# Full weight units of a decoder layer moved as two transfers of half their columns

**Trace summary.** One profiled execution on the slowest core, in us unless ns is written; L12 is line 12 of the kernel. 1 busy time (PEld: TensorE's weight loads), 2 busy tenths in 40 slices (PEclk: granted clock), 3 DMA queues, 4 the chain that ended last, 5 costly groups with the idle time before them and its releaser, 6 DMA issues.

```text
span 229.0 us, 3947 instructions; the slowest of 8 cores (226.7 to 229.0 us)
## 1 busy us (share of the span) xinstructions
PE 216.1 (94%) x1651; PEld 157.1 (69%) x1651; DVE 118.8 (52%) x197; ACT 78.9 (34%) x155; POOL 25.0 (11%) x38
## 2 busy tenths in 40 slices
PE   8899899999999999999999999999999999977673
PEld 8799689997886234478697966875666666844451
DVE  2477856978744496986975245233245531800001
ACT  4567358029220573299804131322101001000002
POOL 1101006994000170000000000000000000000000
PEclk9999999999999999999999999999999999999998
DMA  6999999999999999999999999999999999999931
GB/s 146 277 325 331 331 347 334 336 348 336 345 333 332 329 336 352 331 345 313 329 332 351 342 336 349 326 345 349 341 341 333 332 356 326 323 315 343 341 128 48
DMA packets 11970, 72.79 MB, mean 318 GB/s; under 512 B 1456, under 2 KB 1968, under 8 KB 4272
## 3 DMA queue, kind: packets, MB, share of 16 engines
q1 hardware_dynamic: 11664, 72.36, 94.3%
q10 hardware_dynamic: 288, 0.18, 0.3%
HBM read 72.27 MB, written 0.26 MB: 317 GB/s over the span
## 4 chain that ended last, share of the span: by engine, by line
PE 69%; DMA 18%; DVE 5%; ACT 3%; SPq 2%; issue 1%; DVEq 0%; ACTq 0%
DMA w_raw<-stream 18%; PE ps L783 15%; PE ps L389 8%; PE ps L411 8%; PE ps L390 8%; PE ps L391 8%; PE ps L422 6%; PE ps L659 2%; PE ps L629 1%; DVE x_sq L1104 1%; PE ps L453 1%; DVE probs L1239 1%; ACT probs L935 1%; PE ps L685 1%; PE ps L638 1%
## 5 line engine op out<-in xcount | busy, mean ns | idle before, releaser
L783 PE MATMUL ps<-w_raw,h_f 128*64 128x256 f32 (+1 forms) x384 | 39.0, 362 | 0.0
L783 PEld LDWEIGHTS ps<-w_raw,h_f 128*64 128x64 f32 x384 | 26.1, 137 | 11.9 <-issue 0.5
L810 PE MATMUL ps<-w_raw,f_t 128*64 128x256 f32 x176 | 21.0, 383 | 6.1 <-DMA w_raw<-stream 6.0
L1097 DVE TENSOR_TENSOR w_lo<-w_raw,w_hi 128x336 fp32r<-128x336 f32 (+4 forms) x22 | 21.8, 993 | 6.1 <-ACT w_hi L867 5.6
L867 ACT ACTIVATE w_hi<-w_raw 128x336 fp32r<-128x336 f32 (+4 forms) x22 | 18.8, 869 | 11.5 <-PE ps L391 8.6
L810 PEld LDWEIGHTS ps<-w_raw,f_t 128*64 128x64 f32 x176 | 13.2, 136 | 13.2 <-issue 8.7
L389 PE MATMUL ps<-w_hi,h_hi 128*128 128x336 f32 x60 | 19.4, 324 | 0.8 <-DVE w_lo L1097 0.8
L391 PE MATMUL ps<-w_hi,h_lo 128*128 128x336 f32 x60 | 19.0, 317 | 0.0
L390 PE MATMUL ps<-w_lo,h_hi 128*128 128x336 f32 x60 | 18.9, 316 | 0.0
L411 PE MATMUL ps<-w_raw,h_own 128*64 128x512 f32 (+1 forms) x96 | 18.5, 527 | 0.0
L1361 DVE TENSOR_TENSOR y_t<-ps,gain_row 128x256 f32<-128x256 f32 x2 | 0.8, 425 | 25.0 <-ACT act_row L1044 25.0
(11 more groups left out here) (240 smaller groups left out, 386.5 us busy)
## 6 DMA issues: line engine op xcount, KB each, us to landing
w_raw<-stream SPq DMA_DIRECT2D x59, 1024.0 KB, 21.7
w_raw<-stream SPq DMA_DIRECT2D x3, 672.0 KB, 17.4
x_t<-x SPq DMA_DIRECT2D x3, 512.0 KB, 11.4
w_raw<-stream SPq DMA_DIRECT2D x2, 768.0 KB, 19.0
w_raw<-stream SPq DMA_DIRECT2D x3, 512.0 KB, 29.9
mem_t<-mem SPq DMA_DIRECT2D x1, 1024.0 KB, 25.4
w_raw<-stream SPq DMA_DIRECT2D x3, 256.0 KB, 24.0
x_t<-x SPq DMA_DIRECT2D x2, 256.0 KB, 3.9
```

The costliest lines, as they stand in the source:

```text
L783: last = pe.matmul(ps[b % 2][side * OWN:(side + 1) * OWN, 256 * m:256 * m + n], h_f[:, k, :], w[:, c:c + n], start=k == 0 and m == 0, stop ...
L810: return pe.matmul(ps[5 + part][side * OWN:(side + 1) * OWN, 0:256], f_t[:, first + kk, :], w_raw[SLOT[u]][:, c:c + 256], start=False, sto ...
L1097: dve.tensor_tensor(w_lo[SLOT[u]][:, part], w_raw[SLOT[u]][:, part], fl(w_hi[HI_SLOT[s]][:, v_hi(4 * s + piece) if s < 2 else part]), ALU. ...
```

**Starting point.**

| | before |
|---|---|
| median of 3 runs | 231.1 us |
| the profiled execution's own time | 230.78 us |
| its span, slowest core (all cores) | 229.0 us (226.7 to 229.0) |
| TensorE matmul busy | 216.1 us, 94% |
| VectorE busy, ScalarE busy | 118.8 us, 78.9 us |
| read and written by DMA | 72.79 MB, mean 318 GB/s |
| DMA packets | 11970 |
| weight transfers of 1024 KB | 59, median 21.7 us from issue to landing |

**Task.**

```python
h = rms_norm(x, g_mix)
c_q, c_kv, k_r, sb_q, sb_k, sb_v, gate_a, gate_b = split(h @ w_in)
o_a = latent_attention(c_q, c_kv, k_r, w_uq, w_ukv)
o_b = stick_breaking_attention(sb_q, sb_k, sb_v)
merged = sigmoid(gate_a + b0) * (o_a @ w_a_proj) + sigmoid(gate_b + b1) * (o_b @ w_b_proj)
x = x + merged @ w_o
x = x + cross_attention(rms_norm(x, g_x) @ w_xq, rms_norm(mem, g_mem) @ w_xkv) @ w_xo
hf = rms_norm(x, g_ffn)
x = x + (silu(hf @ w_gate) * (hf @ w_up)) @ w_down
return rms_norm(x, g_final)
```

**Patch.** Every unit of 2048 columns from the first `vb` unit on, but for the last two, is moved as two transfers, each with 1024 columns of all 128 partitions. On the host each half is laid out contiguously, so a row of a transfer is 4 KB where it was 8 KB. Both halves add 16 to the semaphore of their slot, and the count that the users wait for is raised to match. This concerns 58 units. Order, slots and waits stay as they were.

```diff
-TURN = [SLOT[:u + 1].count(SLOT[u]) for u in range(U_END)]
+HALF = 1024
+PARTS = [2 if U_VB <= u < U_END - 2 and UNITS[u][1] == 2 * HALF else 1 for u in range(U_END)]
+TURN = [sum(PARTS[v] for v in range(u + 1) if SLOT[v] == SLOT[u]) for u in range(U_END)]
...
-                sp_q.dma_start(w_raw[SLOT[u]][:, 0:c], stream[OFFS[u]:OFFS[u + 1]].rearrange("(p c) -> p c", p=P)).then_inc(raw_in[SLOT[u]], 16)
+                n = c // PARTS[u]
+                for a in range(0, c, n):
+                    part = stream[OFFS[u] + P * a:OFFS[u] + P * (a + n)]
+                    sp_q.dma_start(w_raw[SLOT[u]][:, a:a + n], part.rearrange("(p c) -> p c", p=P)).then_inc(raw_in[SLOT[u]], 16)
...
-    stream = cat([u.reshape(-1) for u in pieces + units[U_VB:-2] + [units[u][:, a:b] for u in (-2, -1) for a, b in LAST_CUTS[u]]])
+    pieces += [half for u, n in zip(units[U_VB:-2], PARTS[U_VB:-2]) for half in _np.split(u, n, 1)]
+    stream = cat([u.reshape(-1) for u in pieces + [units[u][:, a:b] for u in (-2, -1) for a, b in LAST_CUTS[u]]])
```

**After the run.** Change in run time: +1.6%.

| | before | after |
|---|---|---|
| median | 231.09 us (230.91 to 231.68) | 234.84 us (234.08 to 236.13) |
| ratio | | 1.0162, 95% interval 1.0128 to 1.0196 |
| span of the profiled execution, by core | 226.7 to 229.0 us | 230.5 to 233.0 us |
| DMA packets | 11970 | 20322 |
| rate from 40 to 200 us, the eight cores | 336 to 338 GB/s | 328 to 330 GB/s |

The change costs 3.75 us, 1.6%. In some executions, of either kernel, a few cores are granted a lower TensorE clock; ratios, ranges and the medians of the experiments leave those executions out unless it is said otherwise, and of a profile with such cores only cores at a clock of 0.98 or more are read, where it has any.

The account below looks back on a forecast made before the run. The prediction took the kernel to be bound by its weight stream, with the DMA engines always busy. Issues and queue counted 0, shorter rows 1.1 us: 231.1 + 1.1 = 232.2 us, with 8 in 10 for 229.8 to 236.0.

Parts of the forecast that it names:

- the two windows that the size was read from: Weight stream: 322 and 318 GB/s at 12 to 18 us, 336 at 214 to 217 us, both compared with 341.
- That only the rate can move the end: End of kernel: set by bytes over rate; the change moves no byte and removes no wait.
- The prediction's 3.5 us: After the last transfer that sets the end lands: about 3.5 us of work follow it.
- That the issues and the queue are worth nothing: SyncE's queue: 58 more issues, 19 us, do not reach the end; the DMA engines never run dry; worth 0.
- a queue of a fixed number of rows: Weight queue: if limited by rows, it holds half the bytes after the change, about 14 us of the stream.
- That the added transfers cost the DMA engines nothing: Weight stream: the 58 added transfers got only an issue cost on SyncE; the sum had no term on the DMA engines.
- a loss of about 0.6%, 1.1 us: The 58 units, about 180 us of stream: shorter rows lower the rate by about 0.6%, 1.1 us.
- The other witness: At 12 to 18 us, rows of 4 to 6 KB moved 5 to 7% under 341 GB/s; weighed less.
- That the shared memory might set the rate and rows cost nothing: Weight stream: memory, not DMA engines, sets the rate; 231.0 us, or 230 at best; no chance of its own given.

**Why the prediction came out right, and where its sizes were off.**

The prediction gave 232.2 us with a range of 229.8 to 236.0; 234.84 us was measured, for 231.09 before, a ratio of 1.0162 (1.0128 to 1.0196). The direction and the mechanism held: fewer bytes a second from busy DMA engines, because the rows are more. The size of the loss was 1.1 us for a measured 3.75. There is luck in the hit: the range also held a gain and no change, a slower kernel had a chance of only 0.42, and the two windows that the size was read from could not show it.

**The cause.** The halves double the number of rows that the DMA engines move for the same bytes, and each further row costs an engine some 7 to 9 ns. With rows of 4 KB but still one transfer a unit the kernel was as slow as with the change: 234.23 us, ratio 1.019 (1.015 to 1.023). With rows of 2 KB, again one transfer a unit, it took 242.15 us, ratio 1.0534 (1.0474 to 1.0594). The traces give the price in two ways. The rate is the mean of the cores read, from 40 to 200 us, and an engine that delivers a sixteenth of it needs 16 x 8192 bytes over the rate for 8 KB. The time of a packet is the mean that one row takes of an engine in the same stretch.

| rows | transfers a unit | rate, GB/s | 8 KB take, by the rate | one row takes | for each further row, by the rows |
|---|---|---|---|---|---|
| 8 KB | 1 | 337.1 | 388.8 ns | 386.6 ns | |
| 4 KB | 1 | 331.3 | 395.6 ns | 197.0 ns | 2 x 197.0 - 386.6 = 7.4 ns |
| 4 KB | 2 (the change) | 329.1 | 398.3 ns | 197.6 ns | 8.6 ns |
| 2 KB | 1 | 318.0 | 412.2 ns | 103.0 ns | (4 x 103.0 - 386.6) / 3 = 8.5 ns |

The change adds 8 rows for each of 58 units to every engine, 464 in all, and 58 completions. At 8.6 ns a row the rows are 4.0 us, and at 9.0 ns a completion the completions are 0.5 us. Together that is 4.5 us, for 4.1 us by which the last landing moved and 3.75 us between the medians. By these prices about nine tenths of the loss are rows. What takes the 8 ns, the length of a row or its new place in memory, is not told apart, as every kernel with shorter rows also had another layout in memory.

**That only the rate can move the end.** Right. The DMA engines stayed fully busy until the last landings set in, the rate fell from 337 to 329 GB/s in every stretch alike, and the last landing moved from 222.51 to 226.59 us, which accounts for the difference of the spans, 229.0 and 233.0 us. What follows the landing did not change: 6.5 us to the end of the span before and 6.4 after, the store of the output included. The prediction's 3.5 us for it was too short, which cancels out of the forecast.

**That the issues and the queue are worth nothing.** Right in the time. The median issue rose from 328 to 1050 ns, and yet the share of the DMA engines stayed at 1.00. With whole units, and SyncE held back so that the transfers were issued 17.7 to 18.7 us ahead of landing, as with the change (17.4 to 18.2), the ratio was 0.9994 (0.9925 to 1.0064). That a queue of a fixed number of rows would hold half the bytes, about 14 us of the stream, was not borne out: the transfer that sets the end was issued 20.0 us ahead of its landing with the change, for 28.7 before.

**That the added transfers cost the DMA engines nothing.** The prediction's sum had no term for their completions, and gave no reason. They are small but not nothing. The 58 second transfers put 928 small packets into the queue, one for each engine; each took 9.0 ns, which makes 0.5 us. The rates allow more: 329.1 GB/s with the second transfers for 331.3 without, 0.7%, but on different chips. The times of the whole kernel can't resolve it: the ratio's interval is 1.0128 to 1.0196 with the second transfers and 1.015 to 1.023 without, and the two overlap. The Trainium skill, page DMA: Bandwidth & Descriptors, section "Anatomy of one DMA — SWDGE (gpsimd) path", calls the semaphore write itself essentially free on trn2; here the completion packet, which carries it, took 9.0 ns for the 387 ns of an 8 KB row, which agrees as to its smallness.

**The step that missed: a loss of about 0.6%, 1.1 us.** The prediction priced the shorter rows at 0.6% of the stream's time. This term of the sum was too small: the rate fell by 2.4%, and the kernel took 3.75 us longer. It was weighted down because rows of 4 and 2 KB moved at 336 GB/s between 214 and 217 us, near the 341 taken for rows of 8 KB. Neither number was fit for it. In windows of 3 us the kernel before had between 309 and 360 GB/s from 196 to 217 us, so such a window cannot show a difference of 2%; and 341 was one core in one stretch of 20 us, while 40 to 200 us gave 337. The other witness, 322 and 318 GB/s between 12 and 18 us, overstated the loss (5 to 7% for a measured 2.4%).

**That the shared memory might set the rate and rows cost nothing** (the way to not slower): refuted as far as rows cost something. What sets the 337 GB/s in the first place is open. In the kernel whose issues were held back, cores 2, 3, 6 and 7 drew only 150 to 170 GB/s for 12 us, and the other four stayed at 320 to 339, so it is no limit of the chip as a whole; a limit of the core's own engines and one of a group of cores near it are not told apart by these runs. So it is also open whether the 7 to 9 ns are spent in the engine or between it and the memory.

**What to carry to other kernels.**

Where the DMA engines are busy all the time and the last landing sets the end, count rows as well as bytes: in this kernel each further row cost each engine that moves it some 8 ns. Going from 8 to 4 KB rows took 2% more of the stream's time and going to 2 KB 6% (1.9% and 5.3% of the kernel's). No engine's busy time shows this, as they read as fully busy before and after; the rate and the number of packets do. A row is better kept long, and a transfer may be cut for an early start only where the path needs it, as with the last two units here. To size an effect of 2% in a rate, average the whole steady stretch over several cores: a window of 40 us on one core of the kernel before still read anything from 334 to 342 GB/s.

**What the runs showed of the hardware that was not expected.**

- Two transfers of 64 partitions each, in place of one of 128, with the same rows of 8 KB, took the kernel to 303.58 us at the best and 319.93 in the median of four. The DMA engines were busy all the time and delivered 237 to 305 GB/s on the eight cores, for 337; the rate differed that much between cores with the same work.
- A completion packet took 9.0 ns of an engine with rows of 8, 4 and 2 KB alike, and about 14 ns (12 to 18, by core) with the transfers of 64 partitions.
- SyncE handed over a transfer in 328 ns at the median before, and stood for up to 7.4 us at one issue. Such a stand costs nothing here: with the issues held back the longest was 2.3 to 3.5 us on the four cores read, and the time was the same.
- Holding back the issues to six units in flight did not cost anything that could be measured (0.9994), although the kernel had issued up to 37.3 us ahead of landing before.
- While four cores drew 150 to 170 GB/s, the other four drew no more than at other times (320 to 339).
